# Chunk powers in the x stage, first weights in two halves, and equal-token products apart from the turning of y

## The chip, the cores and the metric

One Trainium2 chip; the kernel runs on all 8 cores, each with the same weights and its own tokens (five blocks of the prompt, three of the sample). The metric is the device time in microseconds (us) of the slowest core. Engines in the text: TensorE (PE in the profile, its weight loads PEld), VectorE (DVE), ScalarE (ACT), GpSimd (POOL), SyncE (SP, which only issues DMAs here).

## The reference

One layer of a bidirectional encoder, then a final norm, for a prompt of 1024 tokens and a sample of 512, all in float32, D_MODEL = 1024:

```python
h = x + W_o( sig(g_s5) * S5branch(xn) + sig(g_conv) * ConvBranch(xn) ),  xn = RMSNorm(x)
h = h + CrossAttn(RMSNorm(h), RMSNorm(mem))
h = h + SwiGLU(RMSNorm(h))

# S5 branch: 32 groups of 16 channels, 64 complex states each, run in both directions
A_bar = exp(A * dt);  B_bar = ((A_bar - 1) / A) * B
y  = Re(C h_forward) + Re(C h_backward) + d * u          # h[t] = A_bar h[t-1] + B_bar u[t]
y  = gelu(y);  s5_out = (y @ w_glu_a) * sigmoid(y @ w_glu_b)
# convolution branch: three taps over tokens
z = gate_c * x_c;  conv_out = (gate_b * conv3(z)) @ w_conv_out
```

## The kernel before

**Tiling.** Each core owns 208 tokens (OWN) and keeps the other 816 tokens of its sequence (REST) for the recurrence only. Tensors lie transposed, channels on the 128 partitions and tokens along the free axis. All dense weights form one stream of 150 slots of 128 x 1024 numbers (512 KB); slot n goes to buffer WR[n % 4]. The stages and their first slots: keys 0, values 8, u 16, conv 20, gate 32, co 48, glu 52, wo 60, q 68, xo 76, gu 84, down 128. Slots up to the co stage are multiplied as they are (whole); later ones are first split into a high and a low part by ScalarE and VectorE (WHI, WLO).

**Order.** Every engine has its own program: a loop over the 150 slots, called ticks here, with the work of a tick written out by hand. Engines run in program order, each at its own pace, and meet at semaphores. TensorE writes results in turn to 4 PSUM banks and may begin a result when VectorE (or, for the values, ScalarE) has taken the one four before it. SyncE issues the load of slot n + 3 in tick n, once slot n - 1 has been used up.

**Start.** SyncE issues four loads of the memory (MEM, 256 KB each), then slot 0, the small parameters and constants, slots 1 to 3 and two tiles of x. ScalarE scales the memory into MN tile by tile; TensorE's first matmuls (keys, L534) need slot 0 and MN.

**x stage.** Tile k of x (128 of the 1024 channels, for all tokens) is loaded into XS, two in flight. In ticks X_TICKS = (2, 4, 5, 7, 8, 10, 11, 13) ScalarE scales it into XF and XO and squares it into SQ, and VectorE adds SQ to XACC. In PARAM_TICKS VectorE works out the powers of A_bar, up to C = 8, and B_bar. When all eight are added, TensorE forms the row sums (L568, in slot 14), ScalarE takes the roots (tick 15) and VectorE refines them (x_norm, tick 15) into RB, RF and RK, by which every result of the u stage is multiplied. GpSimd makes tables VN (v_table) from B_bar: eight forward ones, then, after the roots, two backward ones, then eight tables WQ; VectorE makes six tables VN in ticks 17 to 19.

**S5 in chunks.** Tokens are handled in chunks of 8. In ticks 21 to 28 (S5_TICKS) TensorE turns the VN tables (v_turned, L593) and multiplies u by them (s5_states, L608); ScalarE copies them into VT, SWAP and H, VectorE and GpSimd multiply them by powers of A_bar over 8 tokens, ER and EI, into TERMS (L1444, L387), and VectorE sums them into FOLD. ER and EI are made by chunk_powers in tick 20: from the power of one chunk to those of 1, 2, 4, 8 and 16 chunks and so on up to 17, by raise_powers, in five levels of six multiplications or additions each, on 64, 128, 256, 512 and 64 elements a partition. From tick 29 to 40 VectorE runs the scan, a chain of small steps. In ticks 42 to 45 (Y_TICKS) s5_outputs forms y, chunk rows on partitions, and VectorE copies it to YC.

**Equal tokens and turning.** BD holds the products of B and C at equal tokens and the direct term d; VectorE ends it in tick 35 (same_token). In ticks 46 to 49 (TURN_TICKS) y_turned(k) multiplies the kept u (UO) by BD (L686) and turns YC by matmuls with the identity that add to the same PSUM bank (L689). ScalarE takes the GELU from that bank and rounds it to YH, and VectorE takes the rest, YL. The GLU stage (tick 52) waits for all four.

Of the kernel before, what the change touches and what calls it, by code (L numbers as in the profile page):

```python
# [26 lines left out]
ALU = mybir.AluOpType  # L27
# [63 lines left out]
PARAM_TICKS = (0, 1, 3, 5, 6, 7, 9)  # L91
S5_TICKS = range(SLOT0["conv"] + 1, SLOT0["conv"] + 9)
# [43 lines left out]
def build(nc, io, scratch):  # L136
# [48 lines left out]
    CUTE = [at(f"CUTE{n}", b, [8, GD]) for n, b in enumerate((101.5, 103.5, 75.5, 77.5))]  # L185
# [90 lines left out]
    def _(sp):  # L276
# [18 lines left out]
        for k in range(0, KT, 2):  # L295
            sp.dma_start(MEM[:, k:k + 2, :], io["memT"][:, k:k + 2, :]).then_inc(S(f"mem_in{k // 2}"), 16)
        weights(0)
# [164 lines left out]
    def _(pe):  # L462
# [65 lines left out]
        for n in range(KT):  # L528
            ready(n)
            free(n)  # L530
            for k in range(KT):
                if n == 0:
                    pe.wait_ge(S("mem_scaled"), k + 1)
                last = mm(bank(n)[:, 0:NMEM], WR[n % RAWS][:, k * P:(k + 1) * P], MN[:, k], start=k == 0, stop=k == KT - 1)  # L534
# [121 lines left out]

        def s5_outputs(i):

            if i == 0:
                pe.wait_ge(S("m_made"), NQ // 2)  # L660
                pe.wait_ge(S("blocks_made"), 2)
# [19 lines left out]
        def y_turned(k):  # L681

            pe.wait_ge(S("y_copied"), IN_BAND)
            rows, out = slice(BAND * k, BAND * k + OC), PS[(6, 7, 4, 5)[k]][:, 0:OWN]
            for odd in range(2):
                mm(out.rearrange("p (t c) -> p t c", c=OC)[:, odd::2], BD[:, odd, k], UO[:, k, odd::2],  # L686
                   start=odd == 0, stop=False)
            for t in range(C):
                last = mm(out[:, t * OC:(t + 1) * OC], YC[rows, t].rearrange("c i q -> c (i q)"), ident[rows, rows],  # L689
                          start=False, stop=t == C - 1)  # L690
            last.then_inc(S("y_turned"), 1)

        def s5_work(n):
# [10 lines left out]
            if n == BLOCK_TICK:  # L704
                same_token()
            if n in Y_TICKS:
# [196 lines left out]
    def _(act):  # L903
# [51 lines left out]
        def u_store(m):  # L955

            act.wait_ge(evac, RES0["u"] + 3 * (m + 1))
            copy(UO[:, m], UB[m % 2][:, :, RC:RC + OC]).then_inc(S("u_kept"), 1)
# [101 lines left out]
        for n in range(SLOTS):  # L1060
# [42 lines left out]
            if n == BLOCK_TICK:  # L1103
# [4 lines left out]
                ins.then_inc(S("skip_made"), 1)  # L1108
            if n == Y_TICKS[0]:
# [10 lines left out]
            if n in TURN_TICKS:  # L1120
                k = TURN_TICKS.index(n)
                act.wait_ge(S("y_turned"), k + 1)
                nc.scalar.activation(Y[:, k].rearrange("p (c t) -> p t c", t=C),
                                     PS[(6, 7, 4, 5)[k]][:, 0:OWN].rearrange("p (t c) -> p t c", t=C),
# [663 lines left out]
```

## Time and profile before

| | us |
|---|---|
| median of 2 runs | 598.64 (596.3 to 600.98) |
| the profiled execution's own time | 579.41 |
| its span, slowest core (core 1) | 577.6 |
| spans of the 8 cores | 569.8 to 577.6 |
| TensorE busy | 530.9 (92% of the span) |
| VectorE, ScalarE, GpSimd busy | 409.4, 259.4, 232.2 |
| TensorE's mean granted clock, as a share of full | 0.978 |

The profile is of one execution, on its slowest core; times in it count from the start of the span. A matmul in float32 shows as two records, a transpose as one. The idle time before an instruction stands in brackets with what ended it. The granted clock is 1.00 at 2.4 GHz and 0.5 at 1.2 GHz. Idle time of an engine off the chain of waits costs nothing.

### The profile page before, as it was taken

What the parts mean: (1) busy time and instruction counts of PE and PEld (TensorE: products, weight loads), DVE (VectorE), ACT (ScalarE), POOL (GpSimd) and SP (SyncE); (2) the same over time, 40 slices, a digit from 0 to 9 for tenths busy, and PEclk for the clock granted to TensorE, in tenths of its full rate; (3) what the DMA queues carried; (4) which work ended last, traced back from release to release, by engine and by line L of the source; (5) the groups of instructions that cost most, each with busy time, mean ns of one, the idle gap of its engine ahead of it and who ended that gap; (6) DMA issues with size and microseconds to landing.
All of it is one profiled execution on the core that took longest, in us unless ns stands there. A gap on an engine that the chain in (4) does not pass through costs nothing.

```text
span 577.6 us, 10021 instructions; the slowest of 8 cores (569.8 to 577.6 us)
## 1 busy us (share of the span) xinstructions
PE 530.9 (92%) x3836; PEld 480.7 (83%) x3836; DVE 409.4 (71%) x764; ACT 259.4 (45%) x478; POOL 232.2 (40%) x200
## 2 busy tenths in 40 slices
PE   1999799996989999799998999999999999999993
PEld 1884366665878999789998999998999999999992
DVE  0959598899985788951055777546798888887563
ACT  4425710001545423011645574447766666667440
POOL 6000899996599600000046652003444444440111
PEclk9999999998999999979998999999999999999998
DMA  8997714466622332353326556424676777677621
GB/s 151 323 292 231 254 36 102 104 167 212 195 74 73 111 110 78 125 208 129 109 89 243 180 178 193 137 78 127 204 246 211 222 221 223 218 226 227 224 98 59
DMA packets 33358, 96.56 MB, mean 167 GB/s; under 512 B 5024, under 2 KB 11424, under 8 KB 33312
## 3 DMA queue, kind: packets, MB, share of 16 engines
q1 hardware_dynamic: 28048, 92.14, 50.3%
q10 hardware_dynamic: 4752, 3.79, 3.1%
q8 instruction: 30, 0.49, 0.4%
q0 software_dynamic: 512, 0.01, 0.1%
q14 instruction: 16, 0.13, 0.1%
HBM read 91.31 MB, written 4.62 MB: 166 GB/s over the span
## 4 chain that ended last, share of the span: by engine, by line
PE 74%; DVE 9%; DMA 7%; ACT 5%; issue 2%; POOL 2%; SPq 0%; DVEq 0%; POOLq 0%; ACTq 0%
PE bank L512 22%; PE bank L476 19%; PE bank L479 9%; DMA WR<-W_all 5%; PE bank L466 4%; PE bank L468 4%; PE bank L467 4%; PE bank L534 3%; DMA XS<-xT 2%; DVE CUTE L1224 1%; PE bank L689 1%; PE bank L801 1%; DVE XACC L1359 1%; PE bank L608 1%; POOL TERMS L387 1%
## 5 line engine op out<-in xcount | busy, mean ns | idle before, releaser
L1214 DVE TENSOR_TENSOR WLO<-WR,WHI 128x1024 fp32r<-128x1024 f32 x98 | 121.7, 1245 | 9.1 <-ACT WHI L905 9.0
L905 ACT ACTIVATE WHI<-WR 128x1024 fp32r<-128x1024 f32 x98 | 102.5, 1051 | 15.9 <-DMA WR<-W_all 9.7
L512 PE MATMUL bank<-XF,WR 128*128 128x208 f32 (+1 forms) x512 | 100.0, 351 | 5.8 <-DMA WR<-W_all 4.8
L476 PE MATMUL bank<-HNP,WHI 128*128 128x416 f32 x352 | 104.4, 366 | 0.0
L512 PEld LDWEIGHTS bank<-XF,WR 128*128 128x128 f32 x512 | 93.6, 197 | 9.2 <-DMA WR<-W_all 5.1
L479 PE MATMUL bank<-HNP,WLO 128*128 128x208 f32 x352 | 84.0, 259 | 0.0
L437 POOL TENSOR_TENSOR SUMS<-SUMS,SQS 128x208 f32<-128x208 f32 x20 | 28.3, 1414 | 101.1 <-ACT SQS L992 101.1
L479 PEld LDWEIGHTS bank<-HNP,WLO 128*128 128x128 f32 x352 | 67.0, 190 | 0.0
L476 PEld LDWEIGHTS bank<-HNP,WHI 128*128 128x128 f32 x352 | 63.1, 188 | 0.3 <-DVE WLO L1214 0.2
L352 POOL TENSOR_TENSOR AC<-UP,RB 128x208 f32<-128x208 f32 x22 | 33.0, 1501 | 56.2 <-DVE UP L1564 56.2
L476 PE MATMUL bank<-ACTP,WHI 128*128 128x416 f32 x176 | 52.6, 367 | 0.0
L424 POOL TENSOR_TENSOR CO<-CO,G 128x208 f32<-128x208 f32 x8 | 6.8, 870 | 97.1 <-DVE CO L1607 97.1
L512 PE MATMUL bank<-XO,WR 128*128 128x408 f32 x128 | 44.5, 506 | 0.0
L479 PE MATMUL bank<-ACTP,WLO 128*128 128x208 f32 x176 | 43.8, 256 | 0.0
L534 PE MATMUL bank<-MN,WR 128*128 128x256 f32 x128 | 29.9, 397 | 12.1 <-DMA WR<-W_all 12.1
L512 PEld LDWEIGHTS bank<-XO,WR 128*128 128x128 f32 x128 | 24.2, 190 | 18.3 <-issue 18.3
L534 PEld LDWEIGHTS bank<-MN,WR 128*128 128x128 f32 x128 | 25.4, 200 | 15.8 <-DMA WR<-W_all 12.1
L905 ACT ACTIVATE PART<-bank 128x208 f32<-128x208 f32 x52 | 17.8, 342 | 41.7 <-PE bank L476 41.6
L352 POOL TENSOR_TENSOR VN<-BBX,PVR 128x512 f32<-128x512 f32 x10 | 15.0, 1497 | 51.1 <-DVE BBY L1326 50.4
L479 PEld LDWEIGHTS bank<-ACTP,WLO 128*128 128x128 f32 x176 | 33.6, 191 | 0.0
L476 PEld LDWEIGHTS bank<-ACTP,WHI 128*128 128x128 f32 x176 | 32.5, 188 | 0.0
L905 ACT ACTIVATE SWAP<-bank 64x408 f32<-64x408 f32 x32 | 16.2, 505 | 26.8 <-PE bank L608 23.2
(251 smaller groups left out, 1201.7 us busy)
## 6 DMA issues: line engine op xcount, KB each, us to landing
WR<-W_all SPq DMA_DIRECT2D x150, 512.0 KB, 4.4
XS<-xT SPq DMA_DIRECT2D x8, 513.0 KB, 9.0
scratch_U<-UB ACTq DMA_DIRECT2D x32, 115.0 KB, 4.5
U<-scratch_U SPq DMA_DIRECT2D x4, 920.0 KB, 8.1
MEM<-memT SPq DMA_DIRECT2D x4, 256.0 KB, 5.9
XR<-xT SPq DMA_DIRECT2D x1, 832.0 KB, 14.0
yT<-HR SPq DMA_DIRECT2D x4, 208.0 KB, 2.2
BX<-BX SPq DMA_DIRECT2D x1, 512.0 KB, 8.9
```

The source lines that it names most:

```text
L352: then(nc.gpsimd.tensor_tensor(out, a, b, op))
L424: nc.gpsimd.tensor_tensor(CO[:, j], CO[:, j], G[:, KT + j], ALU.mult).then_inc(S("gated_conv"), 1)
L437: nc.gpsimd.tensor_tensor(SUMS[:], SUMS[:], SQS[k % 2][:], ALU.add).then_inc(S("summed"), 1)
L466: mm(out, w[1], x[0], start=first, stop=False)
L467: mm(out, w[0], x[1], start=False, stop=False)
L468: return mm(out, w[0], x[0], start=False, stop=last)
L476: return mm(out[:, 0:2 * OWN], w[0], x.rearrange("p h t -> p (h t)"), start=first, stop=last)
L479: return mm(out[:, 0:OWN], w[1], x[:, 0], start=False, stop=False)
L512: last = mm(bank(r)[:, 0:width], WR[n % RAWS][:, c * P:(c + 1) * P], x(k), start=k == 0, stop=k == len(cols) - 1)
L534: last = mm(bank(n)[:, 0:NMEM], WR[n % RAWS][:, k * P:(k + 1) * P], MN[:, k], start=k == 0, stop=k == KT - 1)
L905: return nc.scalar.activation(out, in_, ACT.Copy, scale=scale)
L1214: return V.tensor_tensor(out, full, part.bitcast(F32), ALU.subtract)
```

## The change

Three things. (1) chunk_powers moves from tick 20 to tick 12 (CHUNK_TICK) in VectorE's program; the square of RB (RB2) stays in tick 20. Its cuttings CUTE move to another place in SBUF, where UO comes later, so ScalarE's first u_store waits for fold_powers. (2) Slot 0 is loaded in two halves, the first ahead of the first memory piece and the second ahead of the third; TensorE waits for the second half at its fifth contraction tile. (3) The products of UO and BD are made in tick 37 (same_products) into banks 4 and 5, and ScalarE copies them over UO. In ticks 46 to 49 y_turned only turns YC, by transposes, VectorE adds UO and the turned y into UO, and ScalarE takes the GELU from UO.

```diff
--- before.py
+++ after.py
@@ -89,6 +89,7 @@
 
 X_TICKS = (2, 4, 5, 7, 8, 10, 11, 13)
 PARAM_TICKS = (0, 1, 3, 5, 6, 7, 9)
+CHUNK_TICK = 12
 S5_TICKS = range(SLOT0["conv"] + 1, SLOT0["conv"] + 9)
 SCAN_TICKS = 12
 M_TICKS = range(S5_TICKS[-1] + 2, S5_TICKS[-1] + 6)
@@ -182,7 +183,7 @@
     H = at("H", 83, [GD, OC + 2])
     ER, EI = at("ER", 90.25, [SEG + 1, GD]), at("EI", 94.75, [SEG + 1, GD])
     FOLD = at("FOLD", 99.25, [GD, SEGS])
-    CUTE = [at(f"CUTE{n}", b, [8, GD]) for n, b in enumerate((101.5, 103.5, 75.5, 77.5))]
+    CUTE = [at(f"CUTE{n}", b, [8, GD]) for n, b in enumerate((79.5, 81.5, 83.5, 85.5))]
     TURN = at("TURN", 101.5, [SEGS, GD])
     S1, S2 = at("S1", 105.5, [GD]), at("S2", 105.75, [GD])
     VT = [at(f"VT{n}", 194 + 2 * n, [QUAD * P]) for n in range(2)]
@@ -293,8 +294,10 @@
 
         s5_inputs = [(BX, "BX"), (BY, "BY"), (CX, "CX"), (CY, "CY")]
         for k in range(0, KT, 2):
+            if k % 4 == 0:
+                cols = slice(P * k, P * (k + 4))
+                sp.dma_start(WR[0][:, cols], io["W_all"][0][:, cols]).then_inc(S("first_half" if k == 0 else "raw0"), 16)
             sp.dma_start(MEM[:, k:k + 2, :], io["memT"][:, k:k + 2, :]).then_inc(S(f"mem_in{k // 2}"), 16)
-        weights(0)
         for j, name in ((2, "log_dt"), (0, "a_re"), (1, "a_im")):
             sp.dma_start(PA[:, j, :], io[name]).then_inc(S("params_in"), 16)
         for dst, src in ((ones, "ones"), (epsc, "eps"), (sgn, "sgn"), (ident, "ident"), (bgate, "bgate"),
@@ -526,11 +529,16 @@
 
 
         for n in range(KT):
-            ready(n)
+            if n:
+                ready(n)
+            else:
+                pe.wait_ge(S("first_half"), 16)
             free(n)
             for k in range(KT):
                 if n == 0:
                     pe.wait_ge(S("mem_scaled"), k + 1)
+                    if k == KT // 2:
+                        ready(0)
                 last = mm(bank(n)[:, 0:NMEM], WR[n % RAWS][:, k * P:(k + 1) * P], MN[:, k], start=k == 0, stop=k == KT - 1)
             last.then_inc(res, 1)
             if n == 1:
@@ -654,11 +662,20 @@
                               CX[:, d, gs].rearrange("p g q -> p (g q)"), start=True, stop=True)
                 last.then_inc(S("same_token"), 1)
 
+        def same_products():
+
+            pe.wait_ge(S("blocks_made"), 2)
+            for k in range(HT):
+                out = PS[4 + k // 2][:, 256 * (k % 2):256 * (k % 2) + OWN].rearrange("p (t c) -> p t c", c=OC)
+                for odd in range(2):
+                    last = mm(out[:, odd::2], BD[:, odd, k], UO[:, k, odd::2], start=True, stop=True)
+                last.then_inc(S("same_products"), 1)
+
         def s5_outputs(i):
 
             if i == 0:
                 pe.wait_ge(S("m_made"), NQ // 2)
-                pe.wait_ge(S("blocks_made"), 2)
+                pe.wait_ge(S("same_out"), HT)
                 pe.wait_ge(S("scanned"), 1)
                 pe.wait_ge(S("v_staged"), NQ)
                 pe.wait_ge(S("h_turned"), 2)
@@ -681,13 +698,10 @@
         def y_turned(k):
 
             pe.wait_ge(S("y_copied"), IN_BAND)
-            rows, out = slice(BAND * k, BAND * k + OC), PS[(6, 7, 4, 5)[k]][:, 0:OWN]
-            for odd in range(2):
-                mm(out.rearrange("p (t c) -> p t c", c=OC)[:, odd::2], BD[:, odd, k], UO[:, k, odd::2],
-                   start=odd == 0, stop=False)
+            rows = slice(BAND * k, BAND * k + OC)
             for t in range(C):
-                last = mm(out[:, t * OC:(t + 1) * OC], YC[rows, t].rearrange("c i q -> c (i q)"), ident[rows, rows],
-                          start=False, stop=t == C - 1)
+                last = nc.tensor.transpose(PS[(6, 7, 4, 5)[k]][:, t * OC:(t + 1) * OC],
+                                           YC[rows, t].rearrange("c i q -> c (i q)"), ident[rows, rows])
             last.then_inc(S("y_turned"), 1)
 
         def s5_work(n):
@@ -703,6 +717,8 @@
                     m_quad(2 * (n - M_TICKS[0]) + i)
             if n == BLOCK_TICK:
                 same_token()
+            if n == BLOCK_TICK + 3:
+                same_products()
             if n in Y_TICKS:
                 for i in range(2):
                     s5_outputs(2 * (n - Y_TICKS[0]) + i)
@@ -955,6 +971,8 @@
         def u_store(m):
 
             act.wait_ge(evac, RES0["u"] + 3 * (m + 1))
+            if m == 0:
+                act.wait_ge(S("fold_powers"), 1)
             copy(UO[:, m], UB[m % 2][:, :, RC:RC + OC]).then_inc(S("u_kept"), 1)
             for j in range(P // GP):
                 act.dma_start(U_d[:, :, P // GP * m + j].rearrange("s p c -> p s c"), UB[m % 2][GP * j:GP * (j + 1)]
@@ -1106,6 +1124,11 @@
                 for m in range(HT):
                     ins = copy(SKIP[:, m], ident[:], s5d[:, m:m + 1])
                 ins.then_inc(S("skip_made"), 1)
+            if n == BLOCK_TICK + 3:
+                for k in range(HT):
+                    act.wait_ge(S("same_products"), 2 * (k // 2 + 1))
+                    copy(UO[:, k].rearrange("p t c -> p (t c)"), PS[4 + k // 2][:, 256 * (k % 2):256 * (k % 2) + OWN]
+                         ).then_inc(S("same_out"), 1)
             if n == Y_TICKS[0]:
                 act.wait_ge(S("scanned"), 1)
                 for h in range(2):
@@ -1119,10 +1142,9 @@
                                      ).then_inc(S("gate_made"), 1)
             if n in TURN_TICKS:
                 k = TURN_TICKS.index(n)
-                act.wait_ge(S("y_turned"), k + 1)
-                nc.scalar.activation(Y[:, k].rearrange("p (c t) -> p t c", t=C),
-                                     PS[(6, 7, 4, 5)[k]][:, 0:OWN].rearrange("p (t c) -> p t c", t=C),
-                                     ACT.Gelu_apprx_tanh).then_inc(S("y_made"), 1)
+                act.wait_ge(S("y_summed"), k + 1)
+                nc.scalar.activation(Y[:, k].rearrange("p (c t) -> p t c", t=C), UO[:, k], ACT.Gelu_apprx_tanh
+                                     ).then_inc(S("y_made"), 1)
                 act.wait_ge(S("y_made"), k + 1)
                 copy(YH[:, k], Y[:, k]).then_inc(S("y_hi"), 1)
                 if k == HT - 1:
@@ -1422,7 +1444,6 @@
 
         def chunk_powers():
 
-            then(mul(RB2[:], RB[:], RB[:]))
             dve.wait_ge(S("powers_raised"), 2)
             together(V.memset(ER[:, 0], 1.0), V.memset(EI[:, 0], 0.0),
                      V.tensor_scalar(ER[:, 1], PR[:, C], 1.0, None, ALU.mult),
@@ -1638,8 +1659,10 @@
             for q in range(V_POOL, NQ // 2):
                 if n == SLOT0["u"] + 1 + (q - V_POOL) // 2:
                     v_table(q)
+            if n == CHUNK_TICK:
+                chunk_powers()
             if n == SLOT0["conv"]:
-                chunk_powers()
+                then(mul(RB2[:], RB[:], RB[:]))
             if n in S5_TICKS:
                 i = 2 * (n - S5_TICKS[0])
                 for out in (fold_straight, fold_sum):
@@ -1661,6 +1684,9 @@
                                   ).then_inc(S("y_copied"), 1)
             if n in TURN_TICKS:
                 k = TURN_TICKS.index(n)
+                dve.wait_ge(S("y_turned"), k + 1)
+                same = UO[:, k].rearrange("p t c -> p (t c)")
+                V.tensor_tensor(same, PS[(6, 7, 4, 5)[k]][:, 0:OWN], same, ALU.add).then_inc(S("y_summed"), 1)
                 dve.wait_ge(S("y_hi"), k + 1)
                 rest(YL[:, k], Y[:, k], YH[:, k]).then_inc(S("y_lo"), 1)
             if n == SLOT0["q"] + 3:
```

## Rows read from the trace of the kernel before

**Rows 1.** the page's first part

```profile
PE 530.9 (92%) x3836; PEld 480.7 (83%) x3836; DVE 409.4 (71%) x764; ACT 259.4 (45%) x478; POOL 232.2 (40%) x200
```

**Rows 2.** timelines of PE and SP at the start (start us, us, what)

```profile
12.10 8.96 PE L534 MATMUL bank<-MN,WR 128*128 128x256 f32 x32 [12.10 <-DMA WR<-W_all]
...
17.64 0.33 SPq L286 DMA_DIRECT2D WR<-W_all  x1
```

**Rows 3.** timeline of PE, x stage, the row sums of x

```profile
70.16 3.62 PE L568 MATMUL bank<-XACC,ones 128*128 128x210 f32 x6 [3.47 <-DVE XACC L1359]
```

**Rows 4.** chain of waits, from 66 to 71 us (start us, us, what)

```profile
67.95 2.17 DVE XACC L1359
```

**Rows 5.** timeline of PE, conv stage

```profile
140.63 1.08 PE L593 MATMUL bank<-ident,VN 128*128 128x128 f32 x4 [4.95 <-ACT VT L905]
...
168.02 1.13 PE L608 MATMUL bank<-U,VT 128*128 128x128 f32 x8 [1.44 <-DVE TERMS L1444]
```

**Rows 6.** timeline of PE, gate stage

```profile
246.83 10.89 PE L512 MATMUL bank<-XF,WR 128*128 128x208 f32 x48 [4.76 <-DMA WR<-W_all]
```

**Rows 7.** timeline of DVE, x stage, the last three XACC

```profile
59.75 1.22 DVE L1359 TENSOR_TENSOR XACC<-XACC,SQ 128x1026 f32<-128x1026 f32 x1
63.59 1.96 DVE L1359 TENSOR_TENSOR XACC<-XACC,SQ 128x1026 f32<-128x1026 f32 x1 [2.62 <-ACT SQ L933]
67.95 2.16 DVE L1359 TENSOR_TENSOR XACC<-XACC,SQ 128x1026 f32<-128x1026 f32 x1 [2.40 <-ACT SQ L933]
```

**Rows 8.** POOL: timeline; groups by line, 65.5 to 94.7 us

```profile
64.54 1.96 POOL L352 TENSOR_TENSOR VN<-BBX,PVR 128x512 f32<-128x512 f32 x1
...
L352 POOL TENSOR_TENSOR CUTP<-BBY,PVI 128x512 f32<-128x512 f32 x7 | 8.2, 1166 | 0.5
```

**Rows 9.** timeline of DVE, the chunk powers

```profile
137.73 1.23 DVE L1224 TENSOR_TENSOR CUTE<-ER,EI 128x64 f32<-128x64 f32 x1
138.89 0.21 DVE L1224 TENSOR_TENSOR CUTE<-EI,ER 128x64 f32<-128x64 f32 x1
...
140.83 0.28 DVE L1224 TENSOR_TENSOR CUTE<-EI 128x128 f32<-128x128 f32 x1
...
144.95 0.68 DVE L1224 TENSOR_TENSOR CUTE<-EI 128x512 f32<-128x512 f32 x1
...
149.56 0.79 DVE L1436 TENSOR_SCALAR EI<-EI,sgn 128x1088 f32<-128x1088 f32 x1
```

**Rows 10.** groups by line of DVE, 106.2 to 115.4 us

```profile
L1224 DVE TENSOR_TENSOR CUTV<-BBY,PVI 128x512 f32<-128x512 f32 x2 | 3.8, 1887 | 0.0
L1337 DVE TENSOR_TENSOR VN<-VN,CUTV 128x512 f32<-128x512 f32 x2 | 3.2, 1588 | 0.1
```

**Rows 11.** window of 50 to 77 us, all engines (last: PEclk, DMA, GB/s)

```profile
50.00:77.00 27.00, 23.53 (x53) 10.68 (x52) 19.48 (x22) 16.51 (x26) 16.22 (x12) 0.94 0.56 191
```

**Rows 12.** ACT's timeline at the third tile of x; window 12.1 to 40

```profile
39.68 0.47 ACT L905 ACTIVATE XF<-XS,gains 128x210 f32<-128x210 f32 x1 [9.78 <-DMA XS<-xT]
...
12.10:40.00 27.90, 27.90 (x123) 24.34 (x124) 20.87 (x85) 9.37 (x15) 0.00 (x0) 1.00 0.96 297
```

**Rows 13.** PE: chain at the first turn tick; timeline at four V transposes

```profile
275.57 0.42 PE bank L686 x4
275.99 1.11 PE bank L689 x9
...
171.13 0.63 PE L593 MATMUL bank<-ident,VN 128*128 128x128 f32 x4 [0.65 <-ACT VT L905]
```

**Rows 14.** timeline of DVE, gate stage: BD's end and a copy out

```profile
233.16 0.69 DVE L1494 TENSOR_TENSOR BD<-BD,SKIP 128x512 f32<-128x512 f32 x1
233.77 0.37 DVE L1500 TENSOR_TENSOR TG<-bank,RB 128x208 f32<-128x208 f32 x1
```

**Rows 15.** who waited for whom (total us, times, longest)

```profile
ACT Y L1123 <- PE bank L689: 9.9, 4, 4.4
```

**Rows 16.** window 150 to 192 us, columns as in rows 11

```profile
150.00:192.00 42.00, 36.64 (x254) 35.38 (x253) 33.09 (x41) 22.86 (x55) 40.19 (x30) 1.00 0.36 123
```

## The prediction

> **What bounds the kernel now.** I read the page's first part, then the windows by stage, then the chain of waits, then the timelines of the engines around each edit. TensorE is busy for 92% of the span [rows 1], so what counts is where it stands idle, and who holds it. There are five such places near the change. At the start it waits 12.10 us for weights [rows 2]. In the x stage it waits 3.47 us for VectorE's last sum of squares, XACC, before it can form the row sums [rows 3]; the chain of waits runs through that instruction [rows 4]. In the conv stage it waits 4.95 us for ScalarE's copy VT (ScalarE is issuing the stores of u) and later 1.44 us for VectorE's TERMS [rows 5]. In the gate stage it waits 4.76 us for a weight slot [rows 6]. What to see: VectorE's chunk powers (135.1 to 150.3 us) hold TensorE directly for only the 1.44 us, because four result banks and ScalarE's own wait cover the rest. The x stage is the opposite: there VectorE is on the chain, with 2.40 us of idle time ahead of its last XACC [rows 7].
>
> **Part 1, chunk powers moved to slot 12.** In VectorE's program this lies after the XACC of tile 6 (X_TICKS has 11) and before that of tile 7 (tick 13). All of it is on the way to the row sums: TensorE's program stops in slot 14 until x_summed is 7, and the u stage is queued behind it. So is x_norm on VectorE, the roots on ScalarE, and GpSimd's last two V tables, which wait for those roots.
>
> The price hangs on who runs beside it. From 59.9 us GpSimd makes V tables without a gap. XACC takes 1.22 us while GpSimd is idle, and 1.96 and 2.16 us once it runs [rows 7]; GpSimd's first multiply, which starts during such an XACC, takes 1.96 us where the like runs at 1.1 to 1.2 [rows 8]. They take turns. The chunk powers themselves show it: with GpSimd running, 64-element instructions alternate 1.23 and 0.21 us (two for each instruction of GpSimd); afterwards those of 128 and 512 elements take 0.28 and 0.68 [rows 9]. At 512 elements beside GpSimd, VectorE's table instructions take 1.59 and 1.89 us, one for each of GpSimd's [rows 10]. The Trainium skill, SBUF — State Buffer, "Who interferes with whom", says a VectorE instruction with two SBUF inputs and a GpSimd instruction that reads SBUF exclude each other for a whole instruction, and its summary says to put the one that blocks off the critical path; the rows agree, and the rule speaks against this move.
>
> Working: alone, six instructions of a level take 1.5, 2.3 and 3.9 us (128, 256, 512 elements; starts 0.24, 0.38 and 0.64 apart). Beside GpSimd I add 1.0 us to each (1.59 and 1.89 against 0.68 give 0.9 to 1.2): 7.4, 8.3 and 9.8 us. The first eight instructions of 64 elements took 5.4 us beside GpSimd (135.2 to 140.6). That uses 4 + 18 = 22 instructions of GpSimd; between 65.5 us and the end of its eight forward tables it has 21 left (three groups of seven, one of them in [rows 8]), after which it waits for the roots. So the tail (the last level, LIS, and the scaling of EI at 0.79 [rows 9]), 2.1 us, runs alone: 5.4 + 7.4 + 8.3 + 9.8 + 2.1 - 1.0 = 32 us. Bounds: all of it alone is 11 us (15.2 less 4.1 that GpSimd added at the front); with all 21 of GpSimd's instructions let through, 11 + 21 x 1.17 = 35.6 us. I take 32, as the nearest rows (the same instructions, the same partner) show turns. It would start at 65.57, where XACC of tile 6 ends, and end at 97.6. XACC of tile 7 then takes 1.22 and ends at 98.8 instead of 70.1: **+28.7 us** on TensorE. TensorE's clock fell in that wait already before (0.94 over 50 to 77 us [rows 11]), so a longer wait costs no second fall.
>
> What it removes: the 1.44 us [rows 5] go, as VectorE reaches the TERMS some 13 us sooner; the 4.95 us stay, since they are ScalarE's. GpSimd too waited for the powers, but that reaches TensorE only through the same TERMS. **-1.4 us** (0 to -3). GpSimd's ten tables after the roots took 94.75 to 140.4, 45.6 us; they would now run from about 103 to 149, and the first turned terms are wanted near 175: covered by 26 us. The added wait of ScalarE's first u_store on fold_powers is met 15 us or more before it.
>
> **Part 2, the first weights in halves.** TensorE starts once half of slot 0 and two tiles of memory are in, near 8 us instead of 12.10, and then follows the memory pieces. The last of the same 1.5 MB lands where it does now, plus one issue (0.4 us), so slot 0 ends near 14.3 where it now ends at 17.6 (the refill of its slot is issued then [rows 2]). Slot 1's weights are issued right behind and land about then, so TensorE is some 3 us ahead. That reaches the end only if the x stage moves. Its third tile lands at 39.68 after ScalarE waited 9.78 us for it, and the DMA engines were 0.96 busy from 12 to 40 us [rows 12]: the bytes are the limit, and the free 4% of 28 us are about 1.1 us. I take **-1.5 us**, between 0 and -3.5 (TensorE's whole lead); it shifts all that follows.
>
> **Part 3, equal-token products apart.** Now each of the four turn ticks costs TensorE 0.42 us (products) + 1.89 us (16 records of turning) [rows 13]. The products move to slot 37, 1.7 us, ahead of the 4.76 us wait for slot 40's weights [rows 6], whose transfer was issued at 233.64 and hangs on slot 36: hidden, and if that cover went, +1.7. They need BD, ready at 233.85 [rows 14], and TensorE comes to them at 236.5; a miss would hold TensorE behind VectorE. The turning becomes eight transposes of one record each, as the V transposes show (four transposes, four records [rows 13]), against two a matmul here. Per record it is 0.118 (now) to 0.158 us (those four took 0.63): 0.95 to 1.26 us a tick. Saved: 1.05 to 1.36 us a tick, four times, **-4.8 us** (-4.2 to -5.4). TensorE has no idle time from 260 to 299 us, so this goes through to the first weights of the GLU stage, whose issue hangs on TensorE's own slots. By the Trainium skill, TensorE: Matmul & The Clock Gate, "Terms", the transpose mode is 4x faster for FP32; applied to a 0.236 us pair that is 0.47 us a tick and would save 7.4 us in all, an estimate from that page. VectorE's added sum, 0.37 us by one of the same size that reads PSUM [rows 14], comes between transposes and GELU, which already waits for TensorE (9.9 us in four waits [rows 15]); the last y_lo is due 4 us before the GLU stage asks for it, so it is covered. ScalarE's four copies into UO fall where it waits for VectorE.
>
> **Sum.** 28.7 - 1.4 - 1.5 - 4.8 = +21.0 us. The profiled execution took 579.41 us (span 577.6 and 1.8 around it), so the changed kernel would take 600.4. The median of the runs shown is 598.64, 19 us above that execution, which the profile doesn't explain; the same step on it gives 619.6, and I say **620 us**. Some 2% is what a measurement of this kernel tells from no change.
>
> **Rivals.**
> - A, **no turns taken** (not slower): if VectorE's small instructions ran at their own price beside GpSimd, the powers would cost 11 us, the delay would be 11 - 2.4 = 8.6, and the sum +0.9 (about 600 on the median); with TensorE's whole lead passed on, -1. The point from which it decides is powers of 11 us; every us above goes straight to the end. For it: only 2.4 us of slack are lost and 7.7 are won elsewhere. Against it: the 1.23 us rows.
> - B, **GpSimd always first**: 35.6 us and XACC, sum +25; with the starts and the conv wait giving nothing, +27. Median 625.
> - C, **two of VectorE's for each of GpSimd's at every level**: 3.9 + 5.1 for two levels, but then GpSimd has instructions left for the last levels; 5.4 + 3.9 + 5.1 + 9.8 + 3.9 + 2 = 30 us, sum +19. It lies in my own case.
> - D, **the clock falls in the turn ticks**: over their 16 us at half speed it would add some 8 us, sum +29 (628). Against it: the clock was full from 150 to 192 us, where three quarters of the 64 V transposes ran among the conv slots [rows 16]. The Trainium skill (TensorE: Matmul & The Clock Gate, "Part 4: PE-mode transpose") says transposes don't count as busy in the same way; no fall shows at those in the conv stage.
>
> **How the numbers follow.** My case with C: 0.79; A: 0.08; B: 0.08; D: 0.03; faster by over 2% would need A, the whole lead and 9 us more that I can't place: 0.02. My own case spans +14 to +27. The range also has to hold a changed kernel timed near its profiled execution (600 us), and B: 600 to 630. Chances: faster 0.02, same 0.10, slower 0.88.
>
> **What would show it.** After: VectorE's CUTE instructions between two XACC, from about 65 to 97 us, most over 1 us, and GpSimd's V tables at 1.4 us or more beside them; TensorE idle some 32 us before L568's row sums; no wait of TensorE for TERMS in the conv stage; first matmul near 8 us; turn ticks with 8 records and about 1.1 us. I am wrong if the powers take under 20 us there, if the x stage runs more than 3 us ahead before them, or if TensorE waits at slot 37.

## The result, and the profile after

The changed kernel is slower: a median of 598.50 us in 11 runs against 580.78 in 10 of the kernel before, ratio 1.032, 95% interval 1.030 to 1.035, which is +18.7 us (17.3 to 20.2). The profiled execution took 598.76 us (before: 579.41), the spans of its cores 588.4 to 596.8. The sum of the prediction was +21.0. A part of the executions of either kernel takes some per cent longer and is left out of the ratio (without them the medians are 598.4 and 579.6); the two runs of before that the prediction had (596.3 and 600.98) were of that kind, about 3% above six of the eight that followed.

**Where the time went, in the mean of the eight cores.** Starts on TensorE's timelines, before and after:

| start of | before | after | later by |
|---|---|---|---|
| the row sums of x (67.5 to 72.2 us on the cores before, 95.0 to 97.8 after) | 69.3 | 96.3 | 27.0 |
| the conv stage's first V transposes | 133.4 | 161.6 | 28.2 |
| the last states of the conv stage | 193.8 | 220.1 | 26.3 |
| the first y tick | 255.5 | 281.4 | 25.9 |
| the GLU stage | 298.0 | 317.1 | 19.1 |
| the end of the span (its length) | 573.4 | 592.0 | 18.6 |

So part 1 put in more than the end shows. The u stage added 1.2 us, the conv stage gave back 1.9, and the y and turn ticks 6.8. The rows below are of the slowest core, 5 after and 1 before.

The page's first part of after answers to [rows 1]; TensorE works 2.2 us less in a span that is 19 us longer:

```profile
PE 528.7 (89%) x3804; PEld 475.8 (80%) x3804; DVE 417.0 (70%) x768; ACT 260.1 (44%) x482; POOL 230.9 (39%) x200
```

**The x stage.** TensorE's timeline of after, which answers to [rows 3]: start, duration, what, and in brackets the idle time before it and what ended it. The wait for XACC was 3.47 us and is 28.91.

```profile
96.62 3.79 PE L576 MATMUL bank<-XACC,ones 128*128 128x210 f32 x6 [28.91 <-DVE XACC L1381]
100.20 4.44 PE L566 MATMUL bank<-WR,MN 128*128 128x512 f32 x8
104.48 2.98 PE L515 MATMUL bank<-XF,WR 128*128 128x208 f32 x16
```

VectorE's timeline of after says what stood in the way: between XACC of tile 6 and that of tile 7 lie 36 instructions, 29.9 us, none of them after a wait. It answers to [rows 7] (the XACC) and [rows 9] (the same instructions without or with a partner).

```profile
63.38 1.96 DVE L1381 TENSOR_TENSOR XACC<-XACC,SQ 128x1026 f32<-128x1026 f32 x1 [2.62 <-ACT SQ L949]
65.42 0.11 DVE L1448 MEMSET ER<- 128x64 f32 x1
...
66.48 1.08 DVE L1246 TENSOR_TENSOR CUTE<-ER 128x64 f32<-128x64 f32 x1
67.48 0.21 DVE L1246 TENSOR_TENSOR CUTE<-EI 128x64 f32<-128x64 f32 x1
...
71.45 1.35 DVE L1246 TENSOR_TENSOR CUTE<-ER,EI 128x128 f32<-128x128 f32 x1
72.72 0.28 DVE L1246 TENSOR_TENSOR CUTE<-EI,ER 128x128 f32<-128x128 f32 x1
...
74.34 1.20 DVE L1246 TENSOR_TENSOR CUTE<-ER 128x256 f32<-128x256 f32 x1
75.47 1.48 DVE L1246 TENSOR_TENSOR CUTE<-EI 128x256 f32<-128x256 f32 x1
...
82.09 1.47 DVE L1246 TENSOR_TENSOR CUTE<-ER 128x512 f32<-128x512 f32 x1
83.49 1.74 DVE L1246 TENSOR_TENSOR CUTE<-EI 128x512 f32<-128x512 f32 x1
...
95.34 1.22 DVE L1381 TENSOR_TENSOR XACC<-XACC,SQ 128x1026 f32<-128x1026 f32 x1
```

Read the durations in pairs. At 64 and 128 elements a long and a short one alternate: VectorE gets two instructions in for each of GpSimd's. From 256 on each is long: one for one. GpSimd pays less for it. In its tables beside these powers, in groups by line from 65.5 to 94 us of after (count, busy, mean ns, idle), the multiply into CUTP took 1.23 us where [rows 8] show 1.17.

```profile
L370 POOL TENSOR_TENSOR VN<-VN,CUTP 128x512 f32<-128x512 f32 x7 | 9.7, 1391 | 0.5
...
L355 POOL TENSOR_TENSOR CUTP<-BBY,PVI 128x512 f32<-128x512 f32 x7 | 8.6, 1229 | 0.5
```

The window of 50 to 104 us of after (busy times of PE, PEld, DVE, ACT, POOL, then PEclk, DMA, GB/s) gives the clock, up to the start of the u stage: 0.72. [rows 11] had 0.94 up to the same point.

```profile
50.00:104.00 54.00, 25.09 (x55) 11.36 (x54) 48.11 (x61) 16.41 (x25) 34.82 (x27) 0.72 0.32 97
```

**The start**, TensorE's timeline of after against [rows 2]:

```profile
6.49 5.49 PE L542 MATMUL bank<-MN,WR 128*128 128x256 f32 x16 [6.49 <-ACT MN L921]
16.80 5.27 PE L542 MATMUL bank<-MN,WR 128*128 128x256 f32 x16 [4.82 <-DMA WR<-W_all]
```

TensorE starts 5.6 us sooner, and then stands 4.82 us at slot 1, whose weights land at 16.8. On this core it has both slots behind it at 21.9 us, before at 20.9; in the mean of the cores it is 20.5 against 20.7. No lead is left.

**Conv stage**, TensorE's timeline of after against [rows 5] (the waits 4.95 and 1.44):

```profile
167.65 1.09 PE L601 MATMUL bank<-ident,VN 128*128 128x128 f32 x4 [4.60 <-ACT VT L921]
...
195.15 1.13 PE L616 MATMUL bank<-U,VT 128*128 128x128 f32 x8 [1.02 <-DVE TERMS L1465]
```

The wait for TERMS is still there on this core. VectorE's timeline of after shows what it does ahead of them: a W table of its own, beside GpSimd.

```profile
190.16 1.96 DVE L1246 TENSOR_TENSOR CUTW<-CY,PWI 128x576 f32<-128x576 f32 x1
192.16 1.70 DVE L1359 TENSOR_TENSOR WQ<-WQ,CUTW 128x576 f32<-128x576 f32 x1
193.78 0.36 DVE L1435 TENSOR_TENSOR TT<-bank,RB 128x208 f32<-128x208 f32 x1
194.06 1.60 DVE L1465 TENSOR_TENSOR TERMS<-bank,ER 128x408 f32<-128x408 f32 x2
```

The other cores show more than these two. Before, four of the eight (0, 2, 4 and 7) had a second, earlier wait for TERMS, of 0.3 to 1.9 us, right behind the chunk powers. On core 0 the powers end at 147.8 us, and TensorE's timeline of before, core 0, has:

```profile
149.25 1.13 PE L608 MATMUL bank<-U,VT 128*128 128x128 f32 x8 [1.92 <-DVE TERMS L1444]
```

After, that wait is gone on every core. The later wait, behind the W tables, went from 1.4 to 2.4 us (mean 2.0) to 0 to 1.1 (mean 0.5).

**Gate stage and turning**, TensorE's timeline of after, which answers to [rows 6] and [rows 13]:

```profile
263.82 1.93 PE L671 MATMUL bank<-UO,BD 128*128 128x104 f32 x16
265.59 14.42 PE L515 MATMUL bank<-XF,WR 128*128 128x208 f32 x80
282.77 0.65 PE L689 MATMUL bank<-M,U 128*26 128x128 f32 x8 [2.77 <-ACT HB L921]
...
302.22 0.68 PE L703 MATMUL bank<-ident,YC 26*128 26x26 f32 x8
302.83 3.09 PE L515 MATMUL bank<-XF,WR 128*128 128x208 f32 x16
305.85 0.67 PE L703 MATMUL bank<-ident,YC 26*128 26x26 f32 x8
```

The products cost 1.77 us at slot 37 without a wait (BD was ready at 261.4). The wait for slot 40 is gone on this core; in its place TensorE waits 2.77 us for ScalarE's HB, the end of VectorE's scan. Four of the eight cores had such a wait for HB already before (0.9 to 4.2 us). The turning occupies 0.61 us a tick (302.22 to 302.83) where it was 0.42 + 1.89, and the matmuls behind it keep their 3.09 us. TensorE's timeline of before, for the 1.89 (275.92 to 277.81):

```profile
275.92 1.96 PE L689 MATMUL bank<-ident,YC 26*128 26x26 f32 x16
277.81 3.09 PE L512 MATMUL bank<-XF,WR 128*128 128x208 f32 x16
```

On these two cores the first turn tick starts 26.7 us later than before, the first matmul of the GLU stage 20.0 us later (319.33 against 299.38), the end 19.2.

### The profile page after: what moved, and what is told of

It is laid out like the page before. It is cut to its first block, busy times and chain, and to the rows that moved or that the text cites. A ratio compares the mean times of both kernels' runs of the same rounds, so it can differ in the third digit from the quotient of the medians.

```text
span 596.8 us, 9968 instructions; the slowest of 8 cores (588.4 to 596.8 us)
## 1 busy us (share of the span) xinstructions
PE 528.7 (89%) x3804; PEld 475.8 (80%) x3804; DVE 417.0 (70%) x768; ACT 260.1 (44%) x482; POOL 230.9 (39%) x200
## 4 chain that ended last, share of the span: by engine, by line
PE 65%; DVE 18%; ACT 5%; issue 4%; DMA 4%; SPq 1%; ACTq 1%; DVEq 0%
PE bank L515 18%; PE bank L479 18%; PE bank L482 8%; PE bank L469 4%; PE bank L470 4%; PE bank L471 4%; DVE CUTE L1246 3%; DMA WR<-W_all 2%; PE bank L542 2%; DMA XS<-xT 1%; PE bank L817 1%; DVE XACC L1381 1%; DVE S L1481 1%; PE bank L616 1%; DVE S L1480 1%
## 5 line engine op out<-in xcount | busy, mean ns | idle before, releaser
L515 PE MATMUL bank<-XF,WR 128*128 128x208 f32 (+1 forms) x512 | 98.7, 348 | 1.1 <-DVE TG L1521 1.1
L515 PEld LDWEIGHTS bank<-XF,WR 128*128 128x128 f32 x512 | 92.3, 195 | 4.6 <-issue 4.1
L542 PE MATMUL bank<-MN,WR 128*128 128x256 f32 x128 | 31.7, 411 | 11.3 <-ACT MN L921 6.5
L355 POOL TENSOR_TENSOR VN<-BBX,PVR 128x512 f32<-128x512 f32 x10 | 13.7, 1374 | 58.3 <-DVE BBY L1348 50.2
L390 POOL TENSOR_TENSOR TERMS<-SWAP,EI 128x408 f32<-128x408 f32 x16 | 22.3, 1406 | 32.6 <-ACT SWAP L921 32.1
```

Of the source, the lines that this page charges most:

```text
L355: then(nc.gpsimd.tensor_tensor(out, a, b, op))
L390: nc.gpsimd.tensor_tensor(TERMS[i % 2][:, :, :, 1, :], SWAP[i % 2][:], fold_powers(EI, i), ALU.mult).then_inc(S("turned_terms"), 1)
L515: last = mm(bank(r)[:, 0:width], WR[n % RAWS][:, c * P:(c + 1) * P], x(k), start=k == 0, stop=k == len(cols) - 1)
```

## The experiments

Each ratio is against the kernel before on the same chip, whose median was 581.9, 580.0 and 579.8 us in the three groups of runs (the first: part1_only, part2_only, part3_only, parts_2_and_3; the last: turn_by_matmul, changed_w_tables_early, all_but_part1_spread). The ratios rest on 2 to 10 executions each.

Rows of the first group can't be laid beside rows of the others. From 40 to 66 us TensorE's granted clock was 0.86 to 0.91 on every core there. In the kernel before, in the changed one and in the other two groups it was 1.00, but for cores 4 and 5 of part2_slot1_first (0.81). The window of 40 to 66 us of part2_only, core 3 (columns as in [rows 11]):

```profile
40.00:66.00 26.00, 26.00 (x67) 13.61 (x66) 19.85 (x38) 15.05 (x26) 7.24 (x5) 0.89 0.79 257
```

In part2_only, part3_only and parts_2_and_3 TensorE then reaches the row sums after XACC, and waits for it on none of the cores.

**One part alone.** part1_only has CHUNK_TICK, the place of CUTE and the wait of the first u_store:

```diff
+            if n == CHUNK_TICK:
+                chunk_powers()
             if n == SLOT0["conv"]:
-                chunk_powers()
+                then(mul(RB2[:], RB[:], RB[:]))
```

> The kernel before with the first part alone (chunk powers in tick 12, CUTE moved, u_store waiting for fold_powers). Theory: VectorE's powers stand on the way to the row sums of x and take turns with GpSimd, so this part alone costs more than the whole change: the row sums 26 to 27 us later, some 1 us of clock on top and 0.4 to 1.4 us back in the conv stage, and part of the late wait for weights or for the scan moved: +25 to +28 us, ratio 1.043 to 1.048. Rival (the loss comes from the three parts together, each holding up the next): well under +20 us.

Measured: 1.045 (1.041 to 1.049), +26.2 us, as expected, though not by the steps expected. The row sums began at 92.6 to 96.8 us (mean 95.3; in part3_only, the same kernel up to there but for the powers, at 72.0), and the conv stage at 163.2 against 136.7. So in this group the x stage made 23 us of it and the u stage, at a granted clock of 0.93 to 1.00 (0.97 to 1.00 in part3_only), another 3. Part 1 alone accounts for more than the whole loss.

part2_only has the two halves of slot 0 and the two waits of TensorE:

> The kernel before with the second part alone (slot 0 in two halves between the memory pieces). Theory: the lead of TensorE is lost at slot 1, whose weights lie behind the small parameters in the queue and come near 15 to 17 us, and the x stage depends on tiles and VectorE anyway: 0, within 0.5 us either way. Rival (my forecast): the lead passes on in part, -1.5 us.

Measured: 0.997 (0.995 to 0.999), -1.8 us (-3.0 to -0.6). The expectation of nothing missed, by little; the -1.5 of the prediction lies inside. TensorE's timeline of part2_only, the start and the row sums:

```profile
6.30 5.77 PE L541 MATMUL bank<-MN,WR 128*128 128x256 f32 x16 [6.30 <-ACT MN L912]
16.26 5.41 PE L541 MATMUL bank<-MN,WR 128*128 128x256 f32 x16 [4.19 <-DMA WR<-W_all]
...
71.83 1.89 PE L575 MATMUL bank<-XACC,ones 128*128 128x210 f32 x6
```

Little of the lead is left after slot 1 here either (both slots done at 19.7 us in the mean, 19.9 in part3_only). The row sums follow the values without a gap.

part3_only has same_products, ScalarE's copies to UO, the transposes and VectorE's sum:

> The kernel before with the third part alone (equal-token products in tick 37, turning by transposes, VectorE's sum). Theory: the turn ticks give 4 x 1.7 = 6.9 us, the products cost 1.8 us in tick 37, which the wait for slot 40 or the wait for the scan hides at least in part: -5 to -7 us, ratio 0.988 to 0.991. Rival (my forecast): -4.8. Rival (VectorE's sum between transposes and GELU comes on the path): under -3.

Measured: 0.987 (0.984 to 0.990), -7.6 us (-9.3 to -5.9): more than the 4.8 of the prediction. The longest wait for slot 40 was 2.2 us.

parts_2_and_3 has all but part 1:

> The changed kernel with the first part undone. Theory: the sum of parts 2 and 3, -5 to -7 us, and so the fastest of these; the first part is the whole loss. Rival (the parts hold each other up): it would stand above the kernel before.

Measured: 0.985 (0.981 to 0.988), -8.8 us. The parts alone add up to 26.2 - 1.8 - 7.6 = +16.8 against +18.7 for the whole, which their intervals allow.

**Is it the sharing with GpSimd?** part1_gpsimd_waits is part 1 alone, with GpSimd's tables held back until the powers are made:

```diff
         pool.wait_ge(S("mem_sums"), 1)
+        pool.wait_ge(S("fold_powers"), 1)
         for q in range(GROUPS // QUAD):
```

> The first part alone, and GpSimd's eight forward V tables start only when the chunk powers are done (it waits for fold_powers). Nothing else changes. Theory (turns with GpSimd make the powers dear): alone they take 11 us instead of 30, the row sums come 6 to 8 us later than before instead of 26, and the whole costs +6 to +9 us (ratio 1.010 to 1.016); GpSimd has the time, as its last table is wanted near 155 us. Rival (the powers are slow for another reason, such as waits between dependent instructions): the powers stay near 30 us and the run stays near +26, or worse, as GpSimd starts 30 us later.

Measured: 1.012 (1.008 to 1.016), +7.1 us, as expected, from two executions. VectorE's timeline of this kernel, the same instructions as in the fence above:

```profile
65.72 0.23 DVE L1228 TENSOR_TENSOR CUTE<-ER 128x64 f32<-128x64 f32 x1
...
68.24 0.42 DVE L1228 TENSOR_TENSOR CUTE<-ER 128x256 f32<-128x256 f32 x1
...
71.11 0.68 DVE L1228 TENSOR_TENSOR CUTE<-EI 128x512 f32<-128x512 f32 x1
...
76.41 1.22 DVE L1363 TENSOR_TENSOR XACC<-XACC,SQ 128x1026 f32<-128x1026 f32 x1
```

The powers take 11.0 us (65.36 to 76.4) instead of 29.9, and the row sums begin at 76.3 us in the mean of the cores, 7.0 later than before and 19.0 sooner than in part1_only. So of part 1's +26.2 us, 19 are the shared turns and 7 the place itself.

**What is part 3's gain?** turn_by_matmul is part 3 alone, but each transpose is again a matmul with the identity:

```diff
-                last = nc.tensor.transpose(PS[...][:, t * OC:(t + 1) * OC], YC[rows, t]..., ident[rows, rows])
+                last = mm(PS[...][:, t * OC:(t + 1) * OC], YC[rows, t]..., ident[rows, rows], start=True, stop=True)
```

> The third part alone, but the turning of YC is done by plain matmuls with the identity (two records each) as before, into an empty bank; the products stay in tick 37 and VectorE adds. Theory (the gain is the transposes): the turn ticks take 1.9 us instead of 0.6, 5.2 us in all over four, so against the third part alone +5 us, ratio to before 0.995 to 0.998 (the rest of the gain being the 1.7 us of products that move under a wait). Rival (the gain comes from taking the products out of the accumulation): it keeps most of the gain, 0.987 to 0.990.

Measured: 0.997 (0.995 to 0.999), -1.7 us, as expected. TensorE's timeline of it, two of the four turn ticks:

```profile
272.95 1.96 PE L695 MATMUL bank<-ident,YC 26*128 26x26 f32 x16
274.84 3.09 PE L512 MATMUL bank<-XF,WR 128*128 128x208 f32 x16
277.86 1.96 PE L695 MATMUL bank<-ident,YC 26*128 26x26 f32 x16
```

A tick's turning is 1.89 us (272.95 to 274.84), and 0.61 with transposes: 1.28 four times is 5.1 us, and 7.6 - 1.7 = 5.9 was measured between the two kernels, each against its own group. The products' 4 x 0.42 = 1.7 us that left the ticks are the rest. The -1.7 us (-3.1 to -0.3) of this run agree with their being hidden at slot 37.

**Where does the start's lead go?** part2_slot1_first is part 2 alone, with slot 1 issued ahead of the small parameters:

```diff
+        weights(1)
         for j, name in ((2, "log_dt"), (0, "a_re"), (1, "a_im")):
             ...
-        weights(1)
         weights(2)
```

> The second part alone, with slot 1 issued ahead of the small parameters and constants, so that TensorE doesn't wait 4 us for it. Theory (the x stage goes by its tiles and VectorE, not by TensorE's lead): TensorE is 3 to 4 us ahead in the keys, and the end moves by less than 1 us against the second part alone (ratio to before 0.995 to 0.999); the parameters come some 2 us later, which may cost as much. Rival (the lead passes on, once it is not lost at slot 1): 3 us more, ratio 0.991 to 0.993.

Measured: 1.000 (0.998 to 1.003), from three executions. In its profile TensorE has both slots behind it (the row sums of MSQ start) at 18.2 us in the mean of the cores, against 20.7 before. But on the six cores with a full clock it then waits 3.1 to 3.8 us for XACC, where before it waited 1.9 to 3.8, and the row sums begin at 68.8 us in their mean, against 69.3 on all cores before. A lead of TensorE doesn't pass XACC where TensorE waits for it. That this kernel is slower than part2_only isn't shown: the intervals meet, and the groups differ in clock.

**What did the chunk powers stand behind in tick 20?** The two rows of the conv stage looked like a stall of 5 us for ScalarE's stores. parts23_stores_later is parts 2 and 3, with the last u_store behind the first two VT copies:

```diff
-            if 0 <= n - SLOT0["u"] - 1 < HT:
+            if 0 <= n - SLOT0["u"] - 1 < HT - 1:
                 u_store(n - SLOT0["u"] - 1)
...
             if n == S5_TICKS[0] - 1:
                 s5_quad(0)
                 s5_quad(1)
+                u_store(HT - 1)
```

> Parts 2 and 3, and ScalarE issues the last eight stores of u behind its first two copies VT instead of ahead of them. Theory (the 5 us wait of TensorE at its second group of V transposes is ScalarE issuing DMAs, not VectorE): that wait goes, with the 2 us of clock that follow it; some comes back as ScalarE is late for the first states: -4 to -7 us against parts 2 and 3 (ratio to before 0.973 to 0.978). Rival (VectorE's chunk powers, still in tick 20 here, then hold TensorE through TERMS): -1 to -2 only.

Measured: 0.992 (0.988 to 0.996) against 0.985 (0.981 to 0.988) without it, in another group. The expected gain of 4 to 7 us didn't come; that it is a loss isn't shown, as the cores of the profiled executions end at 566.1 us in the mean against 566.9. The rival, that the powers then hold TensorE, was right. TensorE's timeline of it:

```profile
143.11 0.63 PE L600 MATMUL bank<-ident,VN 128*128 128x128 f32 x4 [0.78 <-ACT VT L920]
...
151.35 0.63 PE L600 MATMUL bank<-ident,VN 128*128 128x128 f32 x4 [2.54 <-ACT VT L920]
151.81 4.69 PE L514 MATMUL bank<-XF,WR 128*128 128x210 f32 x16
158.50 1.81 PE L615 MATMUL bank<-U,VT 128*128 128x128 f32 x8 [2.00 <-DVE TERMS L1464]
```

And ScalarE's timeline, in which ACTq is its queue issuing DMAs: six issues keep the SWAP copies waiting 4.77 us.

```profile
144.61 4.75 ACTq L975 DMA_DIRECT2D scratch_U<-UB  x6
149.41 1.03 ACT L920 ACTIVATE SWAP<-bank 64x408 f32<-64x408 f32 x2 [4.77 <-PE bank L615]
```

The profile puts this wait down to TensorE's states, but they were done at 147.5 (146.42 and 1.05) and the copies start when the issues end, at 149.4. The wait of 5 us became one of 0.78, then 2.54, 2.00 and a slot at lower clock (4.69 instead of 3.01). The issue time hadn't gone, only moved, and it had covered the powers: they end at 157.0 here, and the 2.00 us for TERMS stand right behind them. In all TensorE waits 2.9 to 6.1 us for TERMS on the cores of this run, and 0 to 1.9 in parts_2_and_3. The conv stage, from the first V transposes to the last states, takes 60.2 us in the mean, as in the next kernel of the same group, which leaves the stores where they were (60.2).

**W tables.** changed_w_tables_early is the whole change, with VectorE's W tables in tick 20 instead of ticks 21 and on:

```diff
                 then(mul(RB2[:], RB[:], RB[:]))
+                for b in W_VECTOR:
+                    w_table(b)
```

> The changed kernel, and VectorE's two WQ tables are made in tick 20, where it now stands idle, instead of in ticks 21 and 22. Theory (the 1.0 us wait for TERMS that the change left in the conv stage is made by these tables taking turns with GpSimd, not by the chunk powers): that wait goes, and the ratio to before is 1.029 to 1.031, 1 us under the changed kernel. Rival (the wait is ScalarE's and GpSimd's own pace): no difference, 1.032.

Measured: 1.031 (1.027 to 1.035). No wait for TERMS is left on any core, so it was the W tables that made it. The conv stage takes 57.3 us in the mean against 58.4, but the time can't be told from that of the changed kernel (1.032).

**Better versions.** parts23_xr_and_bd_later is parts 2 and 3, with XR's load issued in tick 41 (ahead of the y ticks) instead of tick 36, and with BD and the products after the scan, in ticks 42 and 44:

```diff
-            if n == SLOT0["gate"] + 4:
+            if n == Y_TICKS[0] - 1:
                 sp.wait_ge(S("m_made"), NQ // 2)
-            if n == BLOCK_TICK + 3:
+            if n == Y_TICKS[2]:
                 same_products()
```

> Parts 2 and 3, with the load of XR in tick 41 instead of 36, and BD made and multiplied behind the scan (ticks 42 and 44, banks 6 and 7). Theory (in the gate stage the wait for slot 40 behind XR and the wait for the scan are alternatives, whichever ends last): both must go to gain; here the wait for weights goes and the scan ends 2.8 us sooner: -2 to -4 us against parts 2 and 3 (ratio to before 0.978 to 0.982). Rival (the products' 1.8 us are not hidden once the wait is gone, or weights are late in ticks 42 to 45 instead): 0.

Measured: 0.982 (0.978 to 0.985), -10.7 us, as expected, and faster than both kernels. No wait for slot 40 is left on any core; 2.2 to 2.8 us for HB are.

all_but_part1_spread adds to it the first three levels of the chunk powers in PARAM_TICKS, ahead of GpSimd's tables, and the last store split, four pieces behind the first two VT copies and four a tick later:

```diff
+            for k in (1, 2, 4):
+                raise_powers(ER, EI, k, k, [CUTA[:, j] for j in range(4)])
```

> Parts 2 and 3 with XR and BD later, and the chunk powers split: VectorE makes the powers of A_bar in tick 5, ahead of the third tile of x, the chunk powers' levels of 1, 2 and 4 in tick 6, while GpSimd is still idle, and leaves the levels of 8 and 16 in tick 20; ScalarE issues the last stores of u four behind its first two copies VT and four a tick later. Theory (in the run with the stores alone moved, the chunk powers in tick 20 took the place of ScalarE's wait, as their cover was gone): with both made shorter, TensorE's 5 us wait and its 2 us of clock go at last: 3 to 6 us under the run with XR and BD later, ratio to before 0.971 to 0.977. Rival (VectorE is on the chain of the x stage in tick 6, so what is put there is paid there, or the late stores hold up the weights): 0.980 or more.

Measured: 0.980 (0.976 to 0.984), -11.7 us, at the rival's edge. TensorE's timelines of it, conv stage and x stage:

```profile
139.87 0.63 PE L600 MATMUL bank<-ident,VN 128*128 128x128 f32 x4 [0.78 <-ACT VT L921]
140.33 3.01 PE L514 MATMUL bank<-XF,WR 128*128 128x210 f32 x16
...
150.32 1.13 PE L615 MATMUL bank<-U,VT 128*128 128x128 f32 x8 [0.63 <-DVE TERMS L1473]
```

```profile
73.56 2.61 PE L575 MATMUL bank<-XACC,ones 128*128 128x210 f32 x6 [3.48 <-DVE XACC L1392]
```

The 5 us of VT are gone with little in their place, and the slot behind them takes 3.01 us. The conv stage takes 54.9 us in the mean of the cores, 5.4 less than in the kernel it was built on. But the row sums began at 68.6 to 73.6 us, 71.2 in the mean against 69.0 there, and the conv stage 2.9 us later: the x stage got longer, as the rival had it for the levels put into tick 6, though no run has these alone. Of the 2.6 us that are left at the end of the conv stage 0.7 reach the GLU stage and the end. The two kernels' intervals overlap.

## Why the prediction was right or wrong

**What failed.** The step from the sum to the time: "the same step on it gives 619.6, and I say 620 us". I put the sum on the median of two runs, which lay 19 us above the profiled execution without a reason in the profile, and set the low end, 600, at the changed kernel's time by the profile, with nothing below for the terms' own bounds. The runs showed that the profiled execution was the right footing. The ten-run median of before is 580.78; on it the sum gives 601.8, and on the profiled execution it gave 600.4, where 598.76 came. My own case spanned +14 to +27, which on 580 is 594 to 607. The direction, the costly part and its place came as said; the time, 598.5, lies outside the range because of its footing. That the sum fits so well on the right footing is in part luck: the row sums were forecast +28.7 - 1.5 = +27.2 later and came +27.0, but the powers were 2 us cheaper than said and the start gave next to nothing.

**Part 1, +28.7 predicted; the row sums came 27.0 later on the mean of the cores, +26.5 from slowest core to slowest.** The powers took 29.9 us instead of 32. The mis-sized term is the level of 128 elements: I gave it 1.0 us an instruction (7.4 us), the trace shows two a turn (70.25 to 74.34, 4.1 us), as rival C had it. For 256 elements C's 5.1 was too low and my turns nearer, 8.3 against 7.75 measured; for 512 both had 9.8 against 9.35. The first level took 4.8 us instead of 5.4, and the last level, which I had run alone, still met GpSimd's last table (91.44 to 94.35) and cost more. C's total, 30 us and +19, is nearest to what came, though its price for 256 elements was wrong. The Trainium skill, SBUF — State Buffer, "Who interferes with whom", has the two engines exclude each other for a whole instruction; the trace agrees for 256 elements and more, and part1_gpsimd_waits shows what it is worth here, 19 us. Below that size two of VectorE's short instructions pass in one turn.

**"A longer wait costs no second fall" missed by a little.** The eight value matmuls after the row sums took 4.44 us, not 3.71; the u stage began 27.4 us later (104.48 against 77.11), 0.9 more than the row sums. In part1_only the same step cost some 3 us.

**TERMS, -1.4 predicted, -0.4 seen on the slowest cores, about -2 in the mean of all.** I put the wait of 1.44 us down to the chunk powers. It is VectorE's W tables beside GpSimd, as changed_w_tables_early shows, and part of it stayed. The powers' own wait stood elsewhere, on four cores that I hadn't looked at, and went with them; that on the others ScalarE's issuing hid it is what parts23_stores_later points to, where it shows without that cover. So the size held in the mean, but not for the reason given. In the first group nothing of it shows: the conv stage takes 58.7 us in part1_only and 58.3 in part2_only.

**Part 2, -1.5 predicted, -1.8 measured alone, and little of it in the changed kernel.** I had slot 1's weights land with slot 0's, near 14.3 us, and TensorE 3 us ahead. They land at 16.8, behind the parameters, and the lead ends there; part2_slot1_first gives TensorE its lead and the end nothing. The third tile of x was there at 39.47 instead of 39.68 [rows 12]. The 1.8 us were measured in the group in which TensorE doesn't wait for XACC. There the row sums begin at 70.5 us in part2_only and 70.4 in parts_2_and_3, against 72.0 in part3_only, which has slot 0 whole. The gain is there by the row sums, then, and nothing of VectorE's stands in its way. Where between 20 and 70 us it is won stays open: both slots are done only 0.2 to 0.4 us sooner, and the granted clock from 40 to 66 us was 0.88 to 0.90 against 0.86 to 0.88.

**Part 3, -4.8 predicted, -7.6 measured alone.** The term is the transpose: 0.61 us for eight, where I took four records of 128 columns as the model and wrote 0.95 to 1.26. By rows of the slowest cores the ticks fell by 1.70 us each, 6.8 in all. The Trainium skill, TensorE: Matmul & The Clock Gate, "Terms", gives the transpose mode as 4x faster for FP32, from which the prediction's estimate was 0.47 us a tick; measured is 3.1 times (1.89 to 0.61), nearer to the skill's figure than to my rows. Rival D did not come: matmuls behind the transposes stay at 3.09 us. The products are hidden, as said, and TensorE doesn't wait there; but after the slot's wait has gone the scan is late next (2.77 us for HB), which I had not named. On five of the other cores of after the wait for slot 40 is still there, 0.3 to 4.7 us.

**The rivals.** A asked for powers of 11 us: that is their price without GpSimd, and with it they take 30. B (+25 to +27) was a sum of all parts; it meets only what part 1 cost alone, +26.2, and the powers took 29.9 us, not its 35.6.

## What to carry to other kernels

A block of small VectorE instructions beside a busy GpSimd can cost, on top of its own time, one of GpSimd's instructions for each of its own, or for each two where they are short: count turns, and put such a block where the other engine is idle or where nobody waits, above all not between the last two terms of a sum that everyone needs. Before moving work out of a place, ask what hides it there; a wait put down to one engine may be the cover of another's work. Look at all cores before pricing a wait: the slowest one showed neither the powers' wait nor its going. And a sum from a profile goes on the time of the profiled execution; where a median of few runs disagrees with it, the range has to hold both, each with the bounds of its terms.

## What was not expected of the hardware

- VectorE's short instructions pair up beside GpSimd by size: at 64 and 128 elements a partition 1.00 to 1.35 us and then 0.21 to 0.28; at 256 each 1.20 to 1.48, at 512 each 1.47 to 1.74. Alone they take 0.22, 0.28, 0.42 and 0.68.
- A transpose of 26 x 128 in float32 takes one record and 0.076 us; as a matmul with the identity, two records and 0.236.
- Issuing DMAs held ScalarE's queue for 0.6 to 0.8 us each in long rows (8 in 4.90 us before, 6 in 4.75 in parts23_stores_later, where two ahead of them took 0.80), and moving them moved that time with them.
- The same kernels have another limit at another granted clock. With 0.86 to 0.91 in the x stage (40 to 66 us) TensorE waited for XACC on no core of part2_only, part3_only and parts_2_and_3; with 1.00 it waited 1.9 to 3.8 us on every core of the kernel before.
